# A decoder layer on eight cores: x loaded first, constants on GpSimd's queue, sums ahead of chunk 0, four early chunks in plain fp32

**Profiler page.** How to read it: one execution, slowest core, us unless ns; L and a number is a source line. 1 busy time by engine, 2 the same in 40 slices (tenths; PEclk the granted TensorE clock), 3 DMA queues, 4 the chain that set the end, 5 groups by cost and what they waited for, 6 DMA issues and landing times.

```text
span 1466.0 us, 16975 instructions; the slowest of 8 cores (1435.5 to 1466.0 us)
## 1 busy us (share of the span) xinstructions
PE 1303.9 (89%) x6894; PEld 973.5 (66%) x6894; DVE 1052.6 (72%) x1119; ACT 804.7 (55%) x806; POOL 20.4 (1%) x39
## 2 busy tenths in 40 slices
PE   3799999989999999989999999989778898887766
PEld 1576777776787788878999777657445454455433
DVE  4757687767667778868657666555678988887777
ACT  3645454655636457576533555544546565656665
POOL 0000000000000000000000000100000000000000
PEclk8899999998767799989989999988779989987999
DMA  9766666768756768695654986896899999999994
GB/s 280 268 209 227 243 236 230 243 213 283 222 187 230 251 206 274 223 314 196 215 189 173 324 287 255 285 326 205 304 331 341 342 333 344 335 324 334 346 344 206
DMA packets 56997, 391.44 MB, mean 267 GB/s; under 512 B 6940, under 2 KB 7936, under 8 KB 12048
## 3 DMA queue, kind: packets, MB, share of 16 engines
q1 hardware_dynamic: 53192, 373.90, 75.0%
q0 software_dynamic: 3728, 16.45, 3.5%
HBM read 385.46 MB, written 4.87 MB: 266 GB/s over the span
## 4 chain that ended last, share of the span: by engine, by line
PE 56%; DVE 17%; DMA 15%; ACT 7%; issue 4%; SPq 1%; DVEq 0%; ACTq 0%
DMA raw<-in_w_rest 13%; DVE wL L1391 10%; PE B L743 7%; PE B L740 7%; PE B L760 6%; PE B L761 6%; PE B L764 5%; ACT wH L1081 4%; PE B L788 3%; PE B L789 3%; PE B L798 3%; DMA raw<-in_w_heads 2%; PE B L876 2%; PE B L817 2%; PE B L839 1%
## 5 line engine op out<-in xcount | busy, mean ns | idle before, releaser
L1391 DVE TENSOR_TENSOR wL<-raw,wH 128x2048 fp32r<-128x2048 f32 (+1 forms) x344 | 776.0, 2277 | 230.5 <-ACT wH L1081 230.0
L1081 ACT ACTIVATE wH<-raw 128x2048 fp32r<-128x2048 f32 (+1 forms) x344 | 647.4, 1899 | 213.8 <-DMA raw<-in_w_rest 79.9
L740 PE MATMUL B<-wH,XA 128*84 128x512 f32 (+1 forms) x724 | 221.1, 431 | 33.7 <-ACT wH L1081 21.1
L743 PE MATMUL B<-wL,XA 128*84 128x512 f32 (+1 forms) x724 | 218.9, 428 | 23.6 <-DVE wL L1391 23.2
L743 PEld LDWEIGHTS B<-wL,XA 128*84 128x84 f32 x724 | 118.6, 168 | 99.7 <-DVE wL L1391 41.2
L740 PEld LDWEIGHTS B<-wH,XA 128*84 128x84 f32 x724 | 113.4, 167 | 93.3 <-ACT wH L1081 26.0
L760 PE MATMUL B<-hH,wH 128*128 128x264 f32 x384 | 102.9, 302 | 2.2 <-issue 2.2
L761 PE MATMUL B<-hL,wH 128*128 128x264 f32 x384 | 101.4, 299 | 0.0
L876 PEld LDWEIGHTS B<-stack,Z 84*128 84x128 f32 x444 | 65.4, 217 | 33.5 <-ACT Z L1081 15.2
L760 PEld LDWEIGHTS B<-hH,wH 128*128 128x128 f32 x384 | 78.7, 205 | 5.1 <-issue 4.1
L876 PE MATMUL B<-stack,Z 84*128 84x42 f32 x444 | 64.5, 301 | 18.9 <-ACT Z L1081 10.0
(11 more groups left out here) (269 smaller groups left out, 1609.0 us busy)
## 6 DMA issues: line engine op xcount, KB each, us to landing
raw<-in_w_rest SPq DMA_DIRECT2D x187, 1024.0 KB, 17.5
raw<-in_w_heads SPq DMA_DIRECT2D x160, 1024.0 KB, 7.1
raw<-in_w_rest SPq DMA_DIRECT2D x8, 768.0 KB, 22.8
xa<-in_xa SPq DMA_DIRECT2D x1, 2112.0 KB, 17.3
gtok<-in_xtok POOLq DMA_DIRECT2D x1, 2048.0 KB, 12.6
s0g<-in_s_gla POOLq DMA_DIRECT2D x4, 512.0 KB, 6.0
out_gla_s<-s0g POOLq DMA_DIRECT2D x4, 512.0 KB, 3.1
mem<-in_mem POOLq DMA_DIRECT2D x1, 2048.0 KB, 16.9
```

Of the source, the lines that this page charges most:

```text
L740: pe.matmul(dst, X[:, q * QK + k, :], wh[:, k, :], start=(q == 0 and k == 0), stop=False)
L743: mm = pe.matmul(dst, X[:, q * QK + k, :], wl[:, k, :], start=False, stop=(st["last"] and k == QK - 1))
L1081: return act.activation(dst, src, ACT.Copy, scale=scale)
L1391: return dve.tensor_tensor(dst, x, y, op)
```

**Starting point.**

- time, median of 3 (lowest, highest): 1459.98 us (1458.63, 1464.27)
- span of the profiled execution, slowest core: 1466.0 us
- spans of the 8 cores: 1435.5 to 1466.0 us
- TensorE busy: 1303.9 us, 89%
- VectorE busy: 1052.6 us, 72%
- ScalarE busy: 804.7 us, 55%
- GpSimd busy: 20.4 us, 1%
- HBM traffic: 385.46 MB read, 4.87 MB written

**Computes.**

```python
def rmsnorm(x, g):
    xf = x.astype(jnp.float32)
    y = xf * lax.rsqrt(jnp.mean(xf * xf, axis=-1, keepdims=True) + EPS)
    return (y * g.astype(jnp.float32)).astype(x.dtype)

def hybrid_layer(x, mem_k, mem_v, s_gla, s_hgrn, conv_buf, lb, p):
    h = rmsnorm(x, p['norm_mix_g'])
    z = h @ p['w_in']              # 2048 x D_IN
    gq, gk, gv, gg, ga, hq, hf, hi, hg, mix_a, mix_b = jnp.split(z, offsets, axis=-1)
    a_logit = (ga @ p['gla_w_a_up'] + p['gla_b_a']).astype(jnp.float32)
    ...  # gated linear attention (GLA) and HGRN2, merged by gates
    x = x + (o_mix @ p['w_out']).astype(x.dtype)
    ...  # attention to a memory, then a causal ConvFFN
```

**Change tried.** SyncE's queue loads x in four pieces ahead of all weights; GpSimd's queue loads the constants. Eight moving chunks stand ahead of the first key tile, one stands behind each of the two tiles of group 0, and two more in the last group (6 in place of 4). The squares, column sums and root of all tokens stand ahead of the loop over chunks, and the four scalings and splits of x begin one to three chunks sooner. The middle two chunks of the first two blocks (chunks 1, 2, 5 and 6) join `WHOLE`: neither ScalarE nor VectorE splits them.

```diff
--- before.py
+++ after.py
@@ -163,13 +163,13 @@
         tile("w_mem_k", t * P, 24 + t, NG)
 
 
-    some(12)
+    some(8)
     for g in STATE_GROUPS:
         for t in range(group_tiles(g)[1]):
             keys(g, t)
             if t == 0 and g:
                 mark("sums", g - 1)
-            some(g)
+            some(1)
         for q in range(KT // QK):
             mixer_value(g, q)
             some(1)
@@ -194,7 +194,7 @@
                     mark("mixed", g)
                 some(t % 2 if g > 3 else 0)
         else:
-            some(4)
+            some(6)
             for t in range(4):
                 mem_key(t)
                 if t == 0:
@@ -272,7 +272,8 @@
 SLOTS = slots()
 
 
-WHOLE = {i for i, st in enumerate(STEPS) if st["w"] == "w_ffn_up" and st["q"] == 1 and st["block"] % 2 == 0}
+WHOLE = {i for i, st in enumerate(STEPS) if st["kind"] == "m" and (st["w"] == "w_ffn_up" and st["q"] == 1 and st["block"] % 2 == 0
+                                                                   or st["block"] < 2 and 0 < st["q"] < 3)}
 SPLIT = [i for i in range(NCH) if i not in WHOLE]
 
 
@@ -306,14 +307,11 @@
         dve[e + late].append((consumer, n))
 
 
-    act[1].append(("all_squares", 0))
-    pe[3].append(("all_sum", 0))
-    dve[3].append(("all_root", 0))
-    act[3].append(("all_root", 0))
     for k in range(4):
-        dve[3 + k].append(("all_scale", k))
-        act[4 + k].append(("all_high", k))
-        dve[5 + k].append(("all_low", k))
+        if k:
+            dve[k - 1].append(("all_scale", k))
+        act[k].append(("all_high", k))
+        dve[k].append(("all_low", k))
     first = TILE_AT[0]
     pe[first - 1].append(("ga", 0))
     act[first - 1].append(("ga", 0))
@@ -613,16 +611,10 @@
 
             sp.dma_start(xT[:], a["xT"]).then_inc(S("xT_in"), 16)
             sp.dma_start(par[:], a["par"]).then_inc(S("par_in"), 16)
-            weights(0)
-            weights(1)
-            sp.dma_start(xa[:], a["xa"]).then_inc(S("xa_in"), 16)
-            for name, dst in (("keep", keep), ("ident", ident), ("stack", stack), ("stack_o", stack_o), ("merge_v", merge_v),
-                              ("seen_before", seen_before), ("seen_own", seen_own), ("seen_sample", seen_sample), ("flags", flags),
-                              ("later", later), ("halo", halo), ("wga", wga)):
-                sp.dma_start(dst[:], a[name]).then_inc(S("const_in"), 16)
-            for k in range(2):
-                sp.dma_start(wa[k][:], a["wa"][:, k * (GH // 2 * GK):(k + 1) * (GH // 2 * GK)]).then_inc(S("const_in"), 16)
-            for i in range(2, NCH):
+            for k in range(4):
+                c = slice(4 * k, 4 * k + 4)
+                sp.dma_start(xa[:, c, :], a["xa"][:, c, :]).then_inc(S(f"xa_in{k}"), 16)
+            for i in range(NCH):
                 weights(i)
             for b in range(2):
                 sp.wait_ge(S("y_ready"), 2 * b + 2)
@@ -634,6 +626,12 @@
         def _(pool):
             pool.memset(ones[:], 1.0).then_inc(S("made"), 1)
             pool.memset(PT[:], 0.0).then_inc(S("made"), 1)
+            for name, dst in (("wga", wga), ("stack", stack), ("ident", ident), ("keep", keep), ("stack_o", stack_o), ("merge_v", merge_v),
+                              ("seen_before", seen_before), ("seen_own", seen_own), ("seen_sample", seen_sample), ("flags", flags),
+                              ("later", later), ("halo", halo)):
+                pool.dma_start(dst[:], a[name]).then_inc(S("const_in"), 16)
+            for k in range(2):
+                pool.dma_start(wa[k][:], a["wa"][:, k * (GH // 2 * GK):(k + 1) * (GH // 2 * GK)]).then_inc(S("const_in"), 16)
 
             def load_state(g):
                 if is_gla(g):
@@ -682,11 +680,6 @@
 
         @block.tensor
         def _(pe):
-            def column_sums(src, n, sem):
-                for t in range(KT):
-                    mm = pe.matmul(SUM[:, 0:n], ones[:], src[:, t, 0:n], start=(t == 0), stop=(t == KT - 1))
-                mm.then_inc(sem, 1)
-
             def one_sum(sem):
 
                 pe.matmul(SUM[:, 0:T], ones[:], half[:, 0:T], start=True, stop=True).then_inc(sem, 1)
@@ -1017,10 +1010,6 @@
                         for k in range(QK):
                             mm = pe.matmul(SUM[:, 0:M], ones[:], sqm[arg][:, k, :], start=(arg == 0 and k == 0), stop=(arg == 3 and k == QK - 1))
                         mm.then_inc(S("mem_summed"), 1)
-                    elif what == "all_sum":
-                        pe.wait_ge(S("mean_ready"), 1)
-                        pe.wait_ge(S("x_squared"), 2)
-                        column_sums(sqx, NA, S("x_summed"))
                     elif what == "ga":
                         ga()
                     elif what == "token_roots":
@@ -1039,6 +1028,12 @@
             pe.wait_ge(S("made"), 2)
             pe.wait_ge(S("x_reduced"), 1)
             one_sum(S("x_summed"))
+            pe.wait_ge(S("mean_ready"), 1)
+            for t in range(KT):
+                if t % 4 == 0:
+                    pe.wait_ge(S("x_squared"), 2 + t // 4)
+                mm = pe.matmul(SUM[:, 0:NA], ones[:], sqx[:, t, :], start=(t == 0), stop=(t == KT - 1))
+            mm.then_inc(S("x_summed"), 1)
             for i, st in enumerate(STEPS):
                 if st["kind"] == "m":
                     if st["block"] == BUP and st["q"] == 0:
@@ -1290,12 +1285,7 @@
                 for what, arg in ACT_AT[i]:
                     if comes_first(what, arg):
                         continue
-                    if what == "all_squares":
-                        act.wait_ge(S("xa_in"), 16)
-                        act.activation(sqx[:], xa[:], ACT.Square).then_inc(S("x_squared"), 1)
-                    elif what == "all_root":
-                        root("mean_ready", 2, guess[:], rs[:], "root_ready")
-                    elif what == "all_high":
+                    if what == "all_high":
                         if arg == 0:
                             act.wait_ge(S("const_in"), 16 * NCONST)
                             copy(wgaH[:], wga[:]).then_inc(S("ga_high"), 1)
@@ -1343,10 +1333,20 @@
             act.wait_ge(S("lower_shifted"), 1)
             act.activation(small[:, 32:64], small[:, 32:64], ACT.Exp).then_inc(S("lower_exp"), 1)
             root("mean_ready", 1, guess[:, 0:T], rs[:, 0:T], "root_ready")
-            split(0)
+
+            def all_squares(k):
+                act.wait_ge(S(f"xa_in{k}"), 16)
+                act.activation(sqx[:, 4 * k:4 * k + 4, :], xa[:, 4 * k:4 * k + 4, :], ACT.Square).then_inc(S("x_squared"), 1)
+
+            all_squares(0)
+            all_squares(1)
             act.wait_ge(S("x_normed"), 1)
             copy(XA[:, :, 0:T], hN[:])
             copy(XS[:, :, 0:L], hN[:, :, NPR:T]).then_inc(S("x_high"), 1)
+            all_squares(2)
+            all_squares(3)
+            split(0)
+            root("mean_ready", 2, guess[:], rs[:], "root_ready")
             for i in range(1, LEAD):
                 split(i)
             for i, st in enumerate(STEPS):
@@ -1670,18 +1670,8 @@
                 for what, arg in DVE_AT[i]:
                     if comes_first(what, arg):
                         continue
-                    if what == "all_root":
-                        dve.wait_ge(S("x_summed"), 2)
-                        settle()
-                        mean(NA)
-                        refine(rs[:], guess[:], half[:], "root_ready", 2)
-                    elif what == "all_scale":
-
-                        for t in range(4 * arg, 4 * arg + 4):
-                            ins = dve.scalar_tensor_tensor(xa[:, t, :], xa[:, t, :], col("mix", t), guess[:], ALU.mult, ALU.mult)
-                            if t < 4 * arg + 3:
-                                own(ins)
-                        ins.then_inc(S("x_normed"), 1)
+                    if what == "all_scale":
+                        all_scale(arg)
                     elif what == "all_low":
                         if arg == 0:
                             dve.wait_ge(S("ga_high"), 1)
@@ -1745,6 +1735,13 @@
                 low_part(XB[:, 4 * b:4 * b + 4, 0:T], XB[:, 4 * b:4 * b + 4, T:2 * T], cols3(VB[1][:, 0:QK * T], T), "att_low")
 
 
+            def all_scale(k):
+                for t in range(4 * k, 4 * k + 4):
+                    ins = dve.scalar_tensor_tensor(xa[:, t, :], xa[:, t, :], col("mix", t), guess[:], ALU.mult, ALU.mult)
+                    if t < 4 * k + 3:
+                        own(ins)
+                ins.then_inc(S("x_normed"), 1)
+
             dve.memset(small[:], 0.0).then_inc(S("small_cleared"), 1)
             dve.wait_ge(S("small_cleared"), 1)
             dve.wait_ge(S("par_in"), 16)
@@ -1762,10 +1759,15 @@
             own(tt(hN[:], xT[:], guess[:, 0:T].rearrange("p (o n) -> p o n", o=1).to_broadcast([P, KT, T]), ALU.mult))
             settle()
             tt(hN[:], hN[:], cols_of("mix", 0, KT, T), ALU.mult).then_inc(S("x_normed"), 1)
-            split(0)
```

(6 more changed lines are left out.)

**Effect.** The kernel now needs 0.96% less time.

| | before | after |
|---|---|---|
| time, median of 20 (lowest, highest) | 1466.93 us (1458.63, 1556.83) | 1451.77 us (1443.47, 1474.81) |
| spans of the 8 cores in the profile | 1435.5 to 1466.0 us | 1426.3 to 1454.3 us |

The ratio after to before is 0.9904, with a 95% interval of 0.9876 to 0.9932: 14 us of 1460 faster (10 to 18). The ratio leaves out executions in which one die ran slower, so it isn't the ratio of the two medians.

What follows compares the result with a forecast made beforehand. It took TensorE to be starved before the first key tile by the transfer queue, then VectorE. Starting that tile 31 us earlier, less 8.2 for deferred chunks and some 3 for clock, gave about 19 us: 1441 us, between 1429 and 1456.

Steps and rivals of the forecast that it cites:

- 31 us won: At the first key tile: it starts near 53 us, 31 us earlier than before.
- The step that blamed the transfer queue: At the start: x and constants pass ahead of chunk 2, idling ScalarE 14.29 us, TensorE 9.58; x squared only at 37.00.
- The prediction's second reading: From 56 to 77 us: VectorE makes weights' low halves, 2.28 us each, between pieces of x, and TensorE waits.
- The end of the sums: Before the chunks: x lands by about 10 us; the 16 sums, 8.99 us before, begin beside the loads and end near 19.
- The length of the first stage: Up to the first key tile, near 53 us: after the sums, chunks 24 us, merges 2, rank-16 gate 6.
- not last: VectorE before the first key tile: splits 6.9 us, scales 6.8, low parts 5.0; done near 41 us, so not last.
- The plain chunks' price: Four plain chunks ahead of the first key tile: 4.01 us each, as such a chunk takes later in this kernel.
- The 8.2 us owed: After the first key tile: four chunks that come later now cost 4 x 2.05 = 8.2 us.
- the 3 us for the clock: Owed back from the gain: some 3 us for a clock that was granted at 0.82 in the starting stretch.
- The rival: Lower later clock, plain chunks at 8 us, last third takes back the rest: 1468 us; no own chance, slower had 0.04.

**Why the prediction was right, and which term was too small.**

Times of a tile in this part are the start of its first matmul, averaged over the 8 cores unless the slowest core is named. "The first key tile" is where the first stage ends; "the first memory key tile" comes some 600 us later, behind all chunks that the change puts off.

**Direction and time.** The forecast was 1441 us, a gain of 19 us, in a range of 1429 to 1456. The measured ratio is 0.9904, a gain of 14 us on 1460, about 1446. Faster came true, at three quarters of the size. (The forecast's own terms, 31 us won less 8.2 and 3 owed back, make 20 rather than 19.)

**The main cause.** At the first key tile the gain comes from squaring x before the chunks of weights are rounded, joined by one of two reliefs for VectorE. Before, x had landed at 19.9 us (issued at 2.6, 17.3 us to landing), but ScalarE squared it at 37.0 us, since roundings of three chunks whose transfers came later stood ahead in its program, the last two at 31.60 and 35.18 us:

```profile
L618 SPq DMA_DIRECT2D xa<-in_xa x1: 429/429/429, 2.6 to 2.6; - x1
DMA to landing us min/median/max: 17.3/17.3/17.3
```
```profile
31.60 1.91 ACT L1081 ACTIVATE wH<-raw 128x2048 fp32r<-128x2048 f32 x1 [0.78 <-DMA raw<-in_w_heads]
35.18 1.91 ACT L1081 ACTIVATE wH<-raw 128x2048 fp32r<-128x2048 f32 x1 [1.67 <-DMA raw<-in_w_heads]
```

With only the squares, sums and scalings moved ahead, the sums ended at 25.8 us in place of 48.0, and the first key tile began 6.0 us earlier (76.4 against 82.4). With the whole change it began at 61.2 us; four chunks of 2.05 us are put off until after it, so the net gain there is 13.0 us. The first memory key tile, which has the same work ahead of it in both kernels, came 12.9 us earlier (657.8 against 670.7), so nothing was lost on the way in this pair. The whole program's ratio says 14 (10 to 18).

**The other 7 us at that tile are reached by either of two parts.** Behind the early sums VectorE is full: with split chunks and the old order of transfers it was busy 29.35 of the 29.60 us until the last low part of x. Loading x first lets it begin 5 to 6 us sooner; four plain chunks take 8.6 us of low halves from it. With the sums moved and four chunks put off, the first key tile came net 5.3 us earlier without either of the two, 11.7 with x loaded first, 12.1 with plain chunks, and 13.0 with both. Taking one of them out of the finished kernel therefore costs the first key tile only 0.9 us (the transfers) or 1.3 us (the plain chunks), and putting one alone into the old kernel does next to nothing there (81.5 and 82.9 against 82.4). Both together with the sums in their old place were not run, so that the sums are needed is shown against each of the two and not against the pair.

**The step that blamed the transfer queue was half right.** The prediction held that x and the constants, passing ahead of chunk 2, made ScalarE wait 14.29 us for that chunk, and that x could for this reason be squared only at 37.00 us. The wait is there, but with the transfers alone reordered the squares still started at 34.95 us, and the first key tile moved by 0.9 us. What held them was the place in ScalarE's program: with the old transfers and the squares moved the sums ended at 25.8 us. The Trainium skill, "DMA: Bandwidth & Descriptors", section "Issuing engines are not separate DMA queues", says that transfers begun by different engines run on the same 16 DMA engines and that using several only saves the time to issue them. The traces agree as far as they go: the DMA engines showed a share of 0.99 between 20 and 31 us before and 1.00 between 20.7 and 60.7 us after. The prediction's second reading, that VectorE's low halves hold TensorE between 56 and 77 us, was right: VectorE was busy 20.91 of those 21 us.

**The end of the sums came near the forecast by two errors that offset each other.** The prediction had all of x landed by about 10 us, the 16 column sums taking 8.99 us behind it, and their end near 19. The last piece landed at 17.4 us: the DMA engines moved 253 GB/s until then, 4.4 MB, of which x is 2.1, as constants and weights passed beside it. But the sums ran as the pieces of x came, 5.44 us of them on the first two, and ended at 20.7. That the end was met so nearly is luck.

**The length of the first stage was too short, and this is the term that was mis-sized.** The prediction put the first key tile at 53 us, 31 us earlier; its own terms (19 until the sums, 24 for eight chunks, 2 for merges, 6 for the gate) add up to 51. On the slowest core the tile began at 60.66 us, 24 earlier (21.2 earlier as the average of the cores). Against 51 that is 9.7 us late. The sums ended 1.7 us late, and TensorE's work from there to the tile was 33.11 us where the terms say 32 (the plain chunks came out as forecast, 15.3 for 16, the gate at 6.8 for 6). The other 6.9 us are waiting of TensorE that the sum had no term for: 1.25, 1.11, 2.25, 0.42, 0.65 and 1.17 us, all but the 0.42 of it for roundings and low halves. The prediction added up VectorE's work and set its end at 41 us, "not last"; the last low part of x ended at 48.4. Its work came out larger, 20.9 us in place of 18.7, and it stood still for 6.8 us, mostly in three waits for ScalarE: 3.38 us for the rounding of chunk 3, whose transfer came at 29.4 us, and 1.22 us twice for high parts of x (the second is shown):

```profile
31.33 2.29 DVE L1391 TENSOR_TENSOR wL<-raw,wH 128x2048 fp32r<-128x2048 f32 x1 [3.38 <-ACT wH L1076]
...
47.17 1.26 DVE L1391 TENSOR_TENSOR hL<-xa,hH 128x1056 fp32r<-128x1056 f32 x1 [1.22 <-ACT hH L1076]
```

The chain that ended last, followed back from the first key tile on the slowest core (start us, us, what), runs over these:

```profile
6.62 22.74 DMA raw<-in_w_heads
...
29.39 1.92 ACT wH L1076
31.33 1.33 DVE wL L1391
...
33.99 1.26 DVE hL L1391
35.25 1.62 DVE xa L1740 x4
...
41.89 1.09 ACT hH L1076
...
43.07 1.26 DVE hL L1391
44.33 1.63 DVE xa L1740 x4
...
46.97 0.57 ACT Z L1076
47.55 1.81 ACT wH L1076
49.38 2.30 DVE wL L1391
51.72 1.80 PE B L736 x4
53.52 6.67 PE B L700 x48
```

In this execution the stage is bound by the arrival of chunk 3, then by ScalarE and VectorE passing x and weights to each other; TensorE's 6.67 us of gate come last.

**The plain chunks' price was right.** The forecast was 4.01 us for each, and 8 us if they ran at half clock. Two of them took 7.06 us at a granted clock of 1.00, 3.53 each, and the other two 8.22 us at 0.86. A split one takes 1.84 us at full clock (before the change two in a row began at 51.53 and 53.37 us) and 2.05 in the forecast. The Trainium skill, "FP8 and Floating Point Precision", section "TensorE Precision Notes", states that true fp32 takes four passes through the array. The trace is in line with it: the four plain matmuls of a chunk took 1.7 to 1.9 times as long as the eight of high and low halves, so one plain matmul took 3.4 to 3.8 times as long as one of those.

**The 8.2 us owed were right; of the 3 us for the clock nothing was left at the first memory key tile.** From the first key tile to that one the deferred chunks, and no more, came back: 21.2 us ahead at the first mark, 12.9 at the second. Halfway some of it could be seen. The stretch up to the first mixed tokens took 236.0 us in place of 228.6, of which two deferred chunks and their merge explain about 5, at a mean granted clock of 0.95 in place of 0.96; the stretch behind it gave this back. The rival, in which the clock and the last third take the gain back (1468 us), did not happen: the spans of the 8 cores in the two profiled executions averaged 1450.7 us before and 1439.7 after, 11 us apart.

**What stays open.** First, why other mixes gave some of it back. Among the seven kernels with twelve chunks ahead of the first key tile, the stretch of equal work from there to the first mixed tokens took 228.6 to 229.8 us in the four with the scalings of x late, at a mean granted clock of 0.954 to 0.962, and 232.6 to 233.9 us in the three with them early, at 0.943 or 0.944. That is a difference of the size of the lost clock, but each is one execution, and what brings the clock down was not tried. With the sums moved ahead and nothing else, the late scalings were as good at the first key tile (75.6 against 76.4 us) and 3.4 us better at the first memory key tile; the whole change with late scalings was not run. Second, what each part is worth further on. Putting off four chunks did nothing at the first key tile with plain chunks, yet the memory key tile came 4.9 us earlier with it than without; with all chunks split it came 7.7 us earlier, and with the old transfers 2.1 us later, where two cores had fallen some 20 us behind. The ratios of these kernels have intervals of half a per cent either way. Averages over all cores and executions are steadier: they put the kernels that lack one of the three parts beside the sums (the transfers, the plain chunks or the putting off) 8.4, 8.6 and 7.6 us below the kernel before, and the one with the sums and scalings alone 3.4 us below, each to within 2.5 to 4 us. The whole change is some 12 to 18 us down by this measure, an estimate across different executions. So each part may be worth more over the program than at the first key tile; no run shows by what.

**What to carry to other kernels.**

When an engine idles for a transfer, look at what stands behind that wait in its own program: here a square whose data had lain ready for 17 us. A part that costs next to nothing when it is taken out alone may still be one of two that cover for each other, so test parts in pairs as well, and against the old kernel as well as the new. A sum of busy times sets an engine's end too early where two engines hand the same tiles back and forth; count the hand-overs as well: here they left VectorE standing for 6.8 us.

**What the runs showed of the hardware.**

For the same 1222 matmuls, core 0 needed 217.59 us of TensorE at a granted clock of 0.97 and 226.79 us at 0.93: over a stretch that TensorE fills, the time follows the clock nearly in full (217.59 x 0.97 / 0.93 is 227). Full speed is 2.4 GHz and the lower of the two levels 1.2; 0.97 and 0.93 are means over stretches. Before the change SyncE's queue issued chunk 2 at 18.69 us, behind the 14 small constants. With those on GpSimd's queue and x first, and nothing else changed, the first key tile came only 0.9 us sooner. In the changed kernel GpSimd was busy 8.23 us until the sums ended, nearly all of it with issuing them.
